# Up and down projection of the feed-forward stage in one block, with the output rows stored from SBUF

### What does this kernel compute?

```python
x = x + _rmsnorm(y @ prm['w_out'][l], prm['norm_post_mix'][l])
h2 = _rmsnorm(x, prm['norm_pre_ffn'][l])
gate, ffn_conv = _causal_dwconv(st['ffn_conv'], h2 @ prm['w_ffn_gate'][l], prm['ffn_conv_w'][l])
f = (jax.nn.gelu(gate, approximate=True) * (h2 @ prm['w_ffn_up'][l])) @ prm['w_ffn_down'][l]
x = x + _rmsnorm(f, prm['norm_post_ffn'][l])
```

### What was edited?

`ffn_up` and `ffn_down` become one function, `ffn`, with one block per layer. While the last up tile is computed, SyncE loads the first three pairs of `f_all` and the third pair of weights, and ScalarE and VectorE split the first two down steps between parts of that tile's work. TensorE goes from the last up tile to the first down step inside the block; the later row tiles of that step wait for the up sums to be read out of their banks. SBUF of the two halves overlaps: `Place` puts buffers of the down half over those of the up half that are done. Each row tile of the result is stored twice, to `x_cur` and to the output, in both layers, and the copy block after the loop is gone. Cut to its core:

```diff
-                    ffn_up(kit, env, io, l, h_hi, h_lo, ahead)
-                    kit.next_stage()
-                ffn_down(kit, env, io, l, NextNorm(nc, c, "fd", 3), ahead)
+                    ffn(kit, env, io, l, h_hi, h_lo, ahead, over)
             kit.next_stage()
-
-        with nc.Block() as b:
-            @b.sync
-            def _(sp):
-                st = Loads(sp, S("st"))
-                st(io["y_prompt"][0], x_cur[0:SEQ, :])
-                st(io["y_sample"][:, 0, :], x_cur[SEQ:TOK, :])
-                st.all_in()
+class Place:
+    def __init__(self, nc, at):
+        self.nc, self.at = nc, -(-at // 32) * 32
+
+    def __call__(self, name, shape, dt=F32):
+        t = self.nc.alloc_sbuf_tensor_at(name, shape, dt, offset=self.at)
+        self.at += -(-4 * math.prod(shape[1:]) // 32) * 32
+        return t
...
+                def load_f(pp):
+                    g, p = pp // PAIRS, pp % PAIRS
+                    if g == 0:
+                        f_stored(sp, 2 * p)
+                        f_stored(sp, 2 * p + 1)
+                    sp.dma_start(fr[:, pp % RING, :, 0:width(g)], f_all[2 * p:2 * p + 2, :, GROUPS[g][0] * P:GROUPS[g][0] * P + width(g)]
+                                 .rearrange("f p n -> p f n")).then_inc(S(f"w_in{pp % RING}"), 16)
...
+                for f in range(NF):
+                    if f + 2 < NF:
+                        load_up(f + 2)
+                    else:
+                        load_down(f + 2 - NF)
+                    if f == NF - 1:
+                        sp.wait_ge(S("summed"), 6 * (NF - 1))
+                        for pp in range(RING):
+                            load_f(pp)
+                        load_w(RING - 1)
+                    sp.wait_ge(S("up_read"), 3 * f + 3)
+                    sp.dma_start(f_all[f:f + 1, :, :].rearrange("a p n -> p (a n)"), fo[:, f % 4]).then_inc(S(f"f_stored{f % 4}"), 16)
...
                 def store(t):
                     sp.wait_ge(S("x2_ready"), t + 1)
                     sp.dma_start(x_cur[rows(t, height(t)), :], xt[0:height(t), t]).then_inc(S("x_stored"), 16)
+                    out = io["y_prompt"][0, rows(t), :] if t < NT else io["y_sample"][:, 0, :]
+                    sp.dma_start(out, xt[0:height(t), t]).then_inc(S("x_stored"), 16)
...
@@ tensor engine, down steps
+                        if s == 0 and i:
+                            up_wait(pe, 6 * NF - 4 + i if i == 1 else 6 * NF - 1)
...
@@ scalar engine
+                    for s in range(3):
+                        act.wait_ge(S("summed"), 6 * f + s + 1)
+                        A.activation(g[:, f % 2, 2 + s * SEG:2 + s * SEG + SEG], ps[:, (6 * f + s) % NBK, 0:SEG],
+                                     ACT.Copy).then_inc(S("gate_read"), 1)
+                        if f == NF - 1 and s < 2:
+                            high(s)
...
@@ vector engine
+                    if f == NF - 1:
+                        low(0)
+                        low(1)
+                    dve.wait_ge(S("gate_read"), 3 * f + 3)
...
-        kit.clear(env["down_ahead"])
+        kit.clear(env["up_ahead"], env["down_ahead"])
```

More of the change, by code:

```diff
@@ L103, in next_stage, with clear @@
         self.sems, self.stage_ctx = {}, ExitStack()
-    def clear(self, kept=None):
-        if kept is not None:
-            self.nc.gpsimd.sem_clear(kept)
+    def clear(self, *kept):
+        for x in kept:
+            self.nc.gpsimd.sem_clear(x)
         self.nc.gpsimd.sem_clear(range(min(self.nums), max(self.nums) + 1))
@@ L159, in program @@
                 with ExitStack() as c2:
+                    over = Place(nc, nc.sbuf_base)
                     h_hi = sb(c2, "h2_hi", [P, KD, ROWS], F32R)
@@ L163, in program, with __init__ @@
                     kit.next_stage()
-                    ffn_up(kit, env, io, l, h_hi, h_lo, ahead)
-                    kit.next_stage()
-                ffn_down(kit, env, io, l, NextNorm(nc, c, "fd", 3), ahead)
+                    ffn(kit, env, io, l, h_hi, h_lo, ahead, over)
             kit.next_stage()
-        with nc.Block() as b:
-            @b.sync
-            def _(sp):
-                st = Loads(sp, S("st"))
-                st(io["y_prompt"][0], x_cur[0:SEQ, :])
-                st(io["y_sample"][:, 0, :], x_cur[SEQ:TOK, :])
-                st.all_in()
 def rows(t, n=P):
     return ds(t * P, n)
+class Place:
[5 more added lines that the diff above has]
+        return t
 class NextNorm:
-    def __init__(self, nc, ctx, stage, rows):
+    def __init__(self, nc, ctx, stage, rows, over=None):
         def sb(name, shape):
+            if over is not None:
+                return over(f"{stage}_{name}", shape)
             return ctx.enter_context(nc.sbuf_tensor(f"{stage}_{name}", shape, F32))
+        self.xt = sb("n_x", [P, TT, D])
         self.xn, self.depth = sb("n_xn", [P, rows, D]), rows
-        self.xt = sb("n_x", [P, TT, D])
         self.h = sb("n_h", [P, 2, KD, P])
@@ L929, in project_out @@
         kit.clear(env["out_ahead"])
[L932 to L1046, removed]
-                    if f:
-                        last_rows(f - 1)
-                    if f >= 2:
-                        act.wait_ge(S("conved"), f - 1)
-                    for s in range(3):
-                        act.wait_ge(S("summed"), 6 * f + s + 1)
-                        nc.scalar.activation(g[:, f % 2, 2 + s * SEG:2 + s * SEG + SEG], ps[:, (6 * f + s) % NBK, 0:SEG],
-                                             ACT.Copy).then_inc(S("gate_read"), 1)
-                    act.wait_ge(S("conved"), f + 1)
-                    nc.scalar.activation(cv[:, f % 2, :], cv[:, f % 2, :], ACT.Gelu_apprx_tanh).then_inc(S("gelu"), 1)
-                last_rows(NF - 1)
-            @b.vector
-            def _(dve):
-                link = Link(dve, S("v"))
-                def low(f):
-                    dve.wait_ge(S("w_high"), f + 1)
-                    nc.vector.tensor_tensor(w_lo[f % 2][:], raw[f % 2], w_hi[f % 2][:].bitcast(F32), ALU.subtract).then_inc(S("w_low"), 1)
-                link(nc.vector.memset(g[:, :, 0:2], 0.0))
-                low(0)
-                for f in range(NF):
-                    if f + 1 < NF:
-                        low(f + 1)
-                    if f == 0:
-                        dve.wait_ge(S("turned"), 1)
-                        link(nc.vector.tensor_copy(side[:].rearrange("p f r -> p (f r)"), ps[:, 7, 0:NF * 19]), S("side_read"))
-                    past = side[:, f, 0:16].rearrange("p (b r) -> p b r", r=2)
-                    cw = [side[:, f, r:r + 1] for r in (16, 17, 18)]
-                    gf, cp, cs = g[:, f % 2], cv[:, f % 2, 0:SEQ], cv[:, f % 2, SEQ:TOK]
-                    dve.wait_ge(S("gate_read"), 3 * f + 3)
-                    link(nc.vector.tensor_scalar(cp, gf[:, 0:SEQ], cw[0], None, ALU.mult))
-                    link(nc.vector.scalar_tensor_tensor(cp, gf[:, 1:1 + SEQ], cw[1], cp, ALU.mult, ALU.add))
-                    link(nc.vector.scalar_tensor_tensor(cp, gf[:, 2:2 + SEQ], cw[2], cp, ALU.mult, ALU.add))
-                    link(nc.vector.tensor_scalar(cs, past[:, :, 0], cw[0], None, ALU.mult))
-                    link(nc.vector.scalar_tensor_tensor(cs, past[:, :, 1], cw[1], cs, ALU.mult, ALU.add))
-                    link(nc.vector.scalar_tensor_tensor(cs, gf[:, 2 + SEQ:2 + TOK], cw[2], cs, ALU.mult, ALU.add), S("conved"))
-                    dve.wait_ge(S("gelu"), f + 1)
-                    if f >= 4:
-                        dve.wait_ge(S(f"f_stored{f % 4}"), 16 * (f // 4))
-                    for s in range(3):
-                        dve.wait_ge(S("summed"), 6 * f + 3 + s + 1)
-                        seg = slice(s * SEG, s * SEG + SEG)
-                        nc.vector.tensor_tensor(fo[:, f % 4, seg], cv[:, f % 2, seg], ps[:, (6 * f + 3 + s) % NBK, 0:SEG],
-                                                ALU.mult).then_inc(S("up_read"), 1)
-        kit.clear(env["up_ahead"])
@@ L1096, in ffn_down, with ffn @@
-def ffn_down(kit, env, io, l, N, ahead):
-    nc, S, ps, mhalf, x_cur, f_all = kit.nc, kit.sem, env["ps"], env["mhalf"], env["x_cur"], env["f_all"]
+def ffn(kit, env, io, l, h_hi, h_lo, ahead, over):
+    nc, S, ps, ident, mhalf = kit.nc, kit.sem, env["ps"], env["ident"], env["mhalf"]
+    x_cur, f_all = env["x_cur"], env["f_all"]
     V, A = nc.vector, nc.scalar
+    NBK = 7
     GROUPS = ((0, 3), (3, 6), (6, 9))
@@ L1118, in sb @@
             return c.enter_context(nc.sbuf_tensor(name, shape, dt))
-        third = sb("fd_raw", [P, 2, D])
-        fr = sb("fd_f", [P, RING, 2, MOST * P])
+        side = sb("fu_side", [P, NF, 19])
+        up_raw = [ahead[:, 2 * q:2 * q + 2].rearrange("p j (k n) -> p j k n", k=KD) for q in range(2)]
+        over_hi = Place(nc, nc.sbuf_base)
+        up_hi = [sb(f"fu_hi{q}", [P, 2, KD, P], F32R) for q in range(2)]
+        up_lo = [sb(f"fu_lo{q}", [P, 2, KD, P], F32R) for q in range(2)]
+        g = sb("fu_g", [P, 2, 2 + TOK])
+        cv = sb("fu_c", [P, 2, TOK])
```

(199 more changed lines are left out.)

### Where does the old version spend its time?

The page is one execution under the profiler, slowest core; times in us unless marked ns, Lnnn a source line. Parts: engine busy times, 40 slices in busy tenths (PEclk is TensorE's granted clock), DMA queues, the critical chain, the costliest instruction groups (busy, mean ns, idle before and its releaser), DMA issues. The chain is left out here.

```text
span 4286.5 us, 56514 instructions
## 1 busy us (share of the span) xinstructions
PE 3762.9 (88%) x22236; PEld 3202.8 (75%) x22236; DVE 1953.8 (46%) x3830; ACT 1288.1 (30%) x2903; POOL 418.6 (10%) x296
## 2 busy tenths in 40 slices
PE   5999698697888999989979978968797989999996
PEld 4888577445667999977768867854465789998775
DVE  3233577664444333335532446776443533332454
ACT  2111255452222221123331114545322322111333
POOL 0035100002100000000001530010120100000000
PEclk9999799798989999999989989988798989999998
DMA  7344312306332222255443531231353222222654
GB/s 241 117 140 164 98 56 64 99 7 246 120 133 71 74 63 72 74 186 192 165 164 105 172 124 60 66 85 53 127 199 110 104 62 75 61 74 74 225 186 168
DMA packets 299836, 500.77 MB, mean 117 GB/s; under 512 B 67141, under 2 KB 226533, under 8 KB 294912
## 3 DMA queue, kind: packets, MB, share of 16 engines
q1 hardware_dynamic: 294299, 421.83, 30.6%
q0 software_dynamic: 4608, 67.11, 3.9%
q10 hardware_dynamic: 656, 8.13, 0.6%
HBM read 391.13 MB, written 125.40 MB: 121 GB/s over the span
## 5 line engine op out<-in xcount | busy, mean ns | idle before, releaser
L1020 PE MATMUL ps<-h_hi,fu_hi 128*128 128x344 f32 x2112 | 682.0, 323 | 18.9 <-DVE fu_lo L1065 18.9
L1022 PE MATMUL ps<-h_hi,fu_lo 128*128 128x344 f32 x2112 | 678.0, 321 | 0.0
L1021 PE MATMUL ps<-h_lo,fu_hi 128*128 128x344 f32 x2112 | 676.8, 320 | 0.0
L561 PE MATMUL ps<-zi_whi,h_hi 128*128 128x468 f32 (+1 forms) x1152 | 433.4, 376 | 53.6 <-DVE zi_wlo L642 53.6
L1020 PEld LDWEIGHTS ps<-h_hi,fu_hi 128*128 128x128 f32 x2112 | 398.4, 189 | 22.5 <-DVE fu_lo L1065 19.7
L1022 PEld LDWEIGHTS ps<-h_hi,fu_lo 128*128 128x128 f32 x2112 | 400.0, 189 | 0.0
L1021 PEld LDWEIGHTS ps<-h_lo,fu_hi 128*128 128x128 f32 x2112 | 398.5, 189 | 0.0
L565 PE MATMUL ps<-zi_wlo,h_hi 128*128 128x468 f32 (+1 forms) x1024 | 384.7, 376 | 0.0
L566 PE MATMUL ps<-zi_whi,h_lo 128*128 128x468 f32 (+1 forms) x1024 | 384.5, 376 | 0.0
L1214 PE MATMUL ps<-fd_whi,fd_fhi 128*128 128x512 f32 x704 | 279.6, 397 | 41.3 <-DVE fd_flo L1302 40.6
L561 PEld LDWEIGHTS ps<-zi_whi,h_hi 128*128 128x128 f32 x1152 | 217.9, 189 | 83.3 <-DVE h_lo L638 38.4
(11 more groups left out here) (633 smaller groups left out, 7018.7 us busy)
## 6 DMA issues: line engine op xcount, KB each, us to landing
w_ahead<-w_ffn_down SPq DMA_DIRECT2D x44, 1024.0 KB, 5.6
z<-zi_z SPq DMA_DIRECT2D x112, 234.0 KB
zi_h<-z SPq DMA_DIRECT2D x64, 384.0 KB, 4.6
f_all<-fu_f SPq DMA_DIRECT2D x44, 516.0 KB, 3.4
w_ahead<-w_ffn_gate SPq DMA_DIRECT2D x44, 512.0 KB, 4.7
w_ahead<-w_ffn_up SPq DMA_DIRECT2D x44, 512.0 KB, 5.9
fd_raw<-w_ffn_down SPq DMA_DIRECT2D x22, 1024.0 KB, 5.5
zi_raw<-w_in SPq DMA_DIRECT2D x24, 936.0 KB, 5.4
```

The lines of the kernel that those rows point to most:

```text
L561: nc.tensor.matmul(out, rows_hi, w_hi[:, i % 2, k, c0], start=(k == 0), stop=False)
L1020: nc.tensor.matmul(out, w_hi[f % 2][:, j, k, :], h_hi[:, k, seg], start=(k == 0), stop=False)
L1021: nc.tensor.matmul(out, w_hi[f % 2][:, j, k, :], h_lo[:, k, seg], start=False, stop=False)
L1022: m = nc.tensor.matmul(out, w_lo[f % 2][:, j, k, :], h_hi[:, k, seg], start=False, stop=(k == KD - 1))
```

### What were the times without the change?

| what | value |
|---|---|
| measured time, median of 3 (lowest, highest) | 4290.7 us (4288.41, 4297.17) |
| the profiled execution's own span | 4286.5 us |
| TensorE busy, weight loads busy | 3762.9 us (88%), 3202.8 us (75%) |
| VectorE, ScalarE, GpSimd busy | 1953.8, 1288.1, 418.6 us |
| TensorE's wait before its first down matmul, first layer (waits) | 13.1 us |
| spacing of the up matmuls in the timeline, 144 per tile | 0.16 us |
| DMA share and traffic just after the down projection starts, 3975 to 4000 us | 0.70, 265 GB/s |
| clock granted to TensorE, 3950 to 3975 us and 3975 to 4000 us | 0.73, 1.00 |

### What did the forecast say?

TensorE was taken to bound both feed-forward halves, waiting for the block change where they meet. From 4290.7 us, 30.5 for the gaps and 15.5 for the copy come off and 2 is added: about 4247 us, range 4239 to 4258.

### What happened to the run time?

The kernel now needs 1.0% less time.

The changed kernel takes 4248.57 us (median of 4 runs, 4240.58 to 4250.82) against 4291.2 us before (4 runs, 4288.41 to 4297.17): 42.6 us less, ratio 0.9897 with a 95% interval of 0.9876 to 0.9918. The profiled execution took 4247.84 us with a span of 4246.2 us. Busy times hardly moved (TensorE 3760.4 us, VectorE 1950.6, ScalarE 1287.9): the same work is done, with fewer holes.

What follows compares the result with a forecast made beforehand.

Steps and rivals of the forecast that it cites:

- The gap at the boundary: Between up and down halves: TensorE's idle 13.1 and 13.2 us almost vanish, 15 to 15.6 us per layer, some 30.5.
- The lower clock: Behind the gap, the first 12 down matmuls take 5.2 us instead of 2.8, about 2.4 us more, which the change removes.
- The fit beside the last up tile: Loads and first splits fit beside the last up tile of about 22 us; the convolution starts hardly later.
- The final copy: End of program: copy issued at 4270.96, span ends at 4286.5, so 15.5 us come off the end.
- the doubled stores: Last rows' second stores cost perhaps 1 us at each layer's end; those of earlier rows are hidden behind TensorE.
- The strongest way to the other side: Extra 8 MB of stores delay pair loads; TensorE starves some 14 us at four group changes, near 4302 us; slower: 0.02.

### Why was the prediction right?

The main cause of the 42.6 us gained is that TensorE no longer stands still between the up and the down projection: 13.1 and 13.2 us of waiting went in the two layers, with 1.9 and 2.4 us of slow matmuls behind it and the 0.3 us of the last up transpose, which the first down matmul now overlaps. In the traces that is 31.0 us. With the two halves in one block and the final copy kept, the kernel took 4261.74 us, 28.2 less than the 4289.96 beside it. The rest is the copy at the end, which nothing overlapped: with the two halves left apart and the rows stored straight to the outputs, the kernel took 4279.57 us, 10.4 less. The two gains add up to 38.6 us, against 42.6 for both together; runs of one kernel spread by 9 to 16 us, and the difference of 4.0 lies within that.

**The gap at the boundary, predicted to vanish with its slow matmuls, 30.5 us in all.** Right in size, and right that the wait goes when loads and splits move beside the last tile. The stretch from the last up transposes to the first squares of the down half fell from 105.4 and 105.9 us to 90.2 and 90.1, so by 31.0 us. The prediction put the wait down to the block change; that was only one of three parts of the 13.2 us, and each part of the merge removed its own:

- leaving one block and entering the next, with the state rows stored ahead of the loads: about 5 us. In one block, with loads (ahead of those stores) and splits left behind the last up tile, the wait is 8.3 and 8.0 us. How these 5 us divide between the stores and the block change was not tried; in the trace before, 2.0 us pass from the first of the three stores' issues to the end of the last, and 3.8 us more until the first load goes out;
- the load: another 5 us. With the loads beside the last tile and only the splits behind it, 3.1 us are left;
- the split: those 3.1 us. With the splits beside the tile as well, the first down matmul follows the last up work by 0.03 us.

The lower clock was a fourth term, and it hardly shrinks with the gap: a wait of 3.1 us still brought the spacing to 0.43 us and cost 1.6 us per layer, against 1.9 and 2.4 us behind the waits of 13.1 and 13.2. So halfway measures would have kept most of it. The granted clock of the 25 us around the boundary was 0.73 before and is 1.00 now. Behind the wait before it was 0.50 (3968 to 3972 us), the lower of the two levels (1.2 GHz), with 0.43 us between matmuls; at the higher level (2.4 GHz) the same matmuls come 0.23 us apart. The Trainium skill, page "TensorE: Matmul & The Clock Gate", section "Part 1: The HAM clock gate", says that the array falls to the lower level after idling and rises again only after sustained work. The traces agree: behind waits of 3.1 to 13.4 us matmuls come 0.43 us apart, and after seven to twelve of them 0.23.

**The fit beside the last up tile.** The first split was predicted to wait for its load until about 7 us into the tile and to be done before the third gate segment near 11 us. It waited until 8.2 us: the load of the first pair was used 6.5 us after its issue, where before it had taken 3.5. The prediction had taken the 5.6 us of a 1 MB weight load for it. That it now goes out right behind such a weight load is the likely reason for the difference, but no run shows that. The second gate segment was read late for it. But the convolution started only 0.4 us later than before, and the last product of the tile still began 0.35 us after the start of the last up matmul, as before, so the slack took it all.

**The final copy, predicted as 15.5 us, less about 1 us at the end of each layer for the doubled stores.** Right. The tail from the last sums to the end of the span fell from 41.9 to 27.7 us: 15.5 less 1.3. The first layer's end grew from 36.9 to 37.9 us.

**The strongest way to the other side: the extra stores starve TensorE at the group changes.** It did not happen. In the down half of the second layer TensorE's other waits, for VectorE's splits and for VectorE to copy the sums out, were 7.2 and 0.7 us with the doubled stores, and 7.1 (20.3 less the 13.2 of the boundary) and 0.4 before.

The sum was 4247 us and the median came out at 4248.57. Its terms were right: it took off 44 us, and the stretches that changed give 44.2. That the median lies within 2 us of it is partly luck, because of scatter that the sum could not hold: sample attention and the output projection of the second layer took 344.3 to 352.0 us over six kernels, with no relation to the change, and in the changed kernel's profiled execution they were 4.2 us slower than before.

### What carries over to other kernels?

Where two stages meet on the engine that bounds both, read the idle time before the second stage's first instruction, and count its parts: the block change, the first load, the first operand preparation. Each part has to be put beside the last tile of the stage before. Moving only some of them leaves a wait, and a short wait can cost clock as well: here 3.1 us of waiting cost another 1.6. A copy at the end of a program that only moves a result which was in SBUF before can go, if the result is stored a second time while it is there. Here the second store of the last rows cost 1.0 to 1.3 us at the end of each layer, and for the earlier rows TensorE's waits show no cost.

### What did the runs show of the hardware?

- A wait of TensorE of only 3.1 us, between two stretches at full pace, was followed by eight matmuls at 0.43 us instead of 0.23, in both layers of the one execution profiled. The slow spacing began 0.3 us after the restart in the first layer and 1.2 us after it in the second; after waits of 8.0 and 13.2 us the first matmuls were slow already.
- At the end of the program, with seven stores issued within 6 us, three DMA issues in a row held SyncE for 1.18 to 1.20 us each, where the others took 0.32 to 0.78. Two of the three stored only 8 rows, so the size of the store doesn't explain it. In the kernel before, one of five stores there reached 1.13 us. What makes an issue long was not tried.
